# Prompt attention in a two-layer decoder step: pairs of heads from large and small query blocks alternate

### Which function is being tuned?

```python
def mla_attend(q_lat, q_rope, ckv, kr, q_pos, k_pos):
    s = (jnp.einsum('bqhr,bkr->bhqk', q_lat, ckv)
         + jnp.einsum('bqhp,bkp->bhqk', q_rope, kr)).astype(jnp.float32) * SM_SCALE
    s = jnp.where(k_pos[None, None, None, :] <= q_pos[None, None, :, None], s, -jnp.inf)
    p = jax.nn.softmax(s, axis=-1).astype(ckv.dtype)
    return jnp.einsum('bhqk,bkr->bqhr', p, ckv)
# prompt: 512 queries in four blocks of 128, 8 heads, causal: block qb sees qb + 1 blocks of 128 keys
...
    yc = jnp.einsum('bthr,rhv->bthv', o_lat, w_uv).reshape(bsz, t, MLA_HEADS * V_HEAD)
    y = jnp.einsum('btm,md->btd', jnp.concatenate([ya, yb, yc], axis=-1), w_out)
```

### Which lines change?

The 16 pairs of heads are taken in another order. Before, it was four pairs of block 0, four of block 1, four of block 2, four of block 3. After, it is a pair of block 3 (four key blocks), then one of block 0 (one key block), four times over, then a pair of block 2 and one of block 1, four times over. The blocks' outputs collect in banks 5, 6, 5, 6 (blocks 3, 0, 2, 1), and are copied out in that order. `ql_copy` and `qr_copy` move from steps 2 and 3 to steps 9 and 11. The first quarter of the output projection, before tile by tile from 0 to 3, takes tiles 3 and 0 first (bank 7) and 1 and 2 later (bank 5); the scores of the new sample keys, which also use bank 7, wait for the first of its two residual additions.

```diff
+        BLOCKS = [3, 2, 1, 0]
+        PAIR_AT = [(qb, j) for two in (BLOCKS[0::3], BLOCKS[1:3]) for j in range(4) for qb in two]
+        O_BANK = {qb: 5 + k % 2 for k, qb in enumerate([3, 0, 2, 1])}
+        LAST_PAIR = {qb: max(k for k in range(16) if PAIR_AT[k][0] == qb) for qb in BLOCKS}
+        DONE = sorted(BLOCKS, key=lambda qb: LAST_PAIR[qb])
+        def block_head(i):
+            qb, j = PAIR_AT[i // 2]
+            return qb, 2 * j + i % 2
+        def o_copied(qb):
+            return DONE.index(qb) + 1
...
                 for i in range(4 * NH):
-                    qb, h = i // NH, i % NH
+                    qb, h = block_head(i)
...
-                    if h == 5 and qb > 0:
-                        ot_copy(qb - 1)
-                    if i == 2:
+                    for qb in DONE[:2]:
+                        if i == 2 * LAST_PAIR[qb] + 6:
+                            ot_copy(qb)
+                    if i == 9:
                         ql_copy()
-                    if i == 3:
+                    if i == 11:
                         qr_copy()
...
-                    qb, j = k // 4, k % 4
-                    if j == 0 and qb >= 2:
-                        pe.wait_ge(ot_taken, count(l, ot_taken, qb - 1))
+                    qb, j = PAIR_AT[k]
+                    if j == 0 and qb in (1, 2):
+                        pe.wait_ge(ot_taken, count(l, ot_taken, o_copied(qb - 1 if qb == 1 else 3)))
...
-                pe.wait_ge(ot_taken, count(l, ot_taken, 3))
-                mix_first(0, range(4))
+                pe.wait_ge(ql_taken, count(l, ql_taken, 1))
+                mix_first(3, range(4))
                 weigh_two(2 * NH - 1)
-                mix_first(0, range(4, KC))
-                mix_first(1)
+                mix_first(3, range(4, KC))
+                mix_first(0).then_inc(y0_made, 1)
...
                 def score_new():
-                    pe.wait_ge(ql_taken, count(l, ql_taken, 1))
+                    pe.wait_ge(y0_taken, count(l, y0_taken, 1))
```

More of the change, by code:

```diff
@@ L775, in ot_copy @@
                 def ot_copy(qb):
-                    act.wait_ge(pv_made, count(l, pv_made, 4 * qb + 4))
-                    act.activation(catT[:, 4:8, P * qb:P * qb + P], v3(PS[:, 5 + qb % 2, :], 4), ACT.Copy).then_inc(ot_taken, 1)
+                    act.wait_ge(pv_made, count(l, pv_made, LAST_PAIR[qb] + 1))
+                    act.activation(catT[:, 4:8, P * qb:P * qb + P], v3(PS[:, O_BANK[qb], :], 4), ACT.Copy).then_inc(ot_taken, 1)
                 def p_scale(i):
-                    qb, h = i // NH, i % NH
+                    qb, h = block_head(i)
                     act.wait_ge(rl_ready, count(l, rl_ready, i + 1))
@@ L803, in _ @@
                         p_scale(i - 1)
-                    if h == 5 and qb > 0:
-                        ot_copy(qb - 1)
-                    if i == 2:
+                    for qb in DONE[:2]:
+                        if i == 2 * LAST_PAIR[qb] + 6:
+                            ot_copy(qb)
+                    if i == 9:
                         ql_copy()
-                    if i == 3:
+                    if i == 11:
                         qr_copy()
                 p_scale(4 * NH - 1)
-                ot_copy(3)
+                ot_copy(DONE[2])
+                ot_copy(DONE[3])
                 def exp_d(n):
@@ L1129, in pt_copy @@
                 def pt_copy(i):
-                    n = i // NH + 1
+                    n = block_head(i)[0] + 1
                     dve.wait_ge(pt_made, count(l, pt_made, i + 1))
@@ L1202, in residual_first @@
                     dve.wait_ge(y0_made, count(l, y0_made, k + 1))
-                    dve.scalar_tensor_tensor(out=X[:, 2 * k:2 * k + 2, 0:256], in0=X[:, 2 * k:2 * k + 2, 0:256], scalar=ALPHA,
-                                             in1=v3(PS[:, 5 - k, :], 2), op0=ALU.mult, op1=ALU.add).then_inc(y0_taken, 1)
+                    two = (X[:, 0:4:3, 0:256], X[:, 1:3, 0:256])[k]
+                    dve.scalar_tensor_tensor(out=two, in0=two, scalar=ALPHA, in1=v3(PS[:, (7, 5)[k], :], 2), op0=ALU.mult, op1=ALU.add
+                                             ).then_inc(y0_taken, 1)
                 for u in range(4):
@@ L1650, in turn_p @@
                         pe.wait_ge(pt_taken, count(l, pt_taken, i - 1))
-                    for j in range(i // NH + 1):
+                    for j in range(block_head(i)[0] + 1):
                         ins = pe.transpose(PS[:, 3 + i % 2, P * j:P * j + P], SP2[:, i % 5, P * j:P * j + P], ident)
@@ L1663, in weigh_two @@
                             h = 2 * j + q
-                            ins = pe.matmul(PS[64 * q:64 * q + 64, 5 + qb % 2, P * j:P * j + P], V[:, b, VH * h:VH * h + VH],
+                            ins = pe.matmul(PS[64 * q:64 * q + 64, O_BANK[qb], P * j:P * j + P], V[:, b, VH * h:VH * h + VH],
                                             PT2[:, 2 * (k % 2) + q, P * b:P * b + P], start=(b == 0), stop=(b == qb))
@@ L1681, in _, with mix_first @@
                 pe.wait_ge(v_act, count(l, v_act, 2))
+                def mix_first(t, steps=range(KC)):
+                    for c in steps:
+                        if c == 4:
+                            pe.wait_ge(ot_taken, count(l, ot_taken, o_copied(t)))
+                        ins = pe.matmul(PS[:, 5 + 2 * (t % 3 == 0), 256 * (t // 2):256 * (t // 2) + 256], catT[:, c, cols(t)], v3(w_outs[0], KC)[:, c, :],
+                                        start=(c == 0), stop=(c == KC - 1))
+                    return ins
                 for i in range(4 * NH):
@@ L1772, in _ @@
                 pe.wait_ge(ot_taken, count(l, ot_taken, 4))
-                mix_first(2)
-                mix_first(3)
+                mix_first(1)
+                mix_first(2).then_inc(y0_made, 1)
                 for n in range(1, HALVES):
```

### What did one profiled run look like?

The page is one execution under the profiler, slowest core; times in us unless marked ns, Lnnn a source line. Parts: engine busy times, 40 slices in busy tenths (PEclk is TensorE's granted clock), DMA queues, the critical chain, the costliest instruction groups (busy, mean ns, idle before and its releaser), DMA issues.

```text
span 1221.0 us, 20126 instructions
## 1 busy us (share of the span) xinstructions
PE 1120.1 (92%) x8142; PEld 847.6 (69%) x8142; DVE 540.4 (44%) x1178; ACT 320.6 (26%) x664; POOL 115.3 (9%) x123
## 2 busy tenths in 40 slices
PE   6999999999999999999399999999999999999940
PEld 6877666665876888888287766666578678888830
DVE  0347357677247211111574726767725541111128
ACT  1232475243211111111121336814331111111110
POOL 0000011122002200000300000113200230000030
PEclk9999979999999999999699999999999999999975
DMA  9692052367505899998740003425651289999853
GB/s 340 206 356 63 22 166 89 109 215 247 203 1 209 274 371 364 364 371 304 276 143 29 1 10 98 144 87 190 242 221 58 79 301 351 368 362 366 323 201 117
DMA packets 72165, 251.52 MB, mean 206 GB/s; under 512 B 9392, under 2 KB 27676, under 8 KB 60828
## 3 DMA queue, kind: packets, MB, share of 16 engines
q1 hardware_dynamic: 55804, 189.40, 43.0%
q0 software_dynamic: 16288, 61.09, 14.9%
HBM read 201.77 MB, written 52.49 MB: 208 GB/s over the span
## 4 chain that ended last, share of the span: by engine, by line
PE 83%; DVE 7%; DMA 5%; ACT 2%; issue 2%; POOL 0%; SPq 0%; DVEq 0%; ACTq 0%
PE PS L1949 19%; PE PS L1552 13%; PE PS L1956 9%; PE PS L1831 6%; PE PS L1714 4%; PE PS L1502 4%; PE PS L1644 3%; PE PS L1749 3%; PE PS L1941 2%; DMA ring<-in_cache,idx_i 2%; PE PS L1603 2%; PE PS L1664 2%; PE PS L1691 2%; PE PS L1732 2%; PE PS L1885 1%
## 5 line engine op out<-in xcount | busy, mean ns | idle before, releaser
L1949 PEld LDWEIGHTS PS<-arena,ring 128*128 128x128 f32 x2048 | 233.4, 192 | 17.1 <-issue 17.1
L1949 PE MATMUL PS<-arena,ring 128*128 128x128 f32 x2048 | 234.1, 275 | 1.8 <-DVE arena L1398 1.7
L1552 PE MATMUL PS<-xt_mem,ring 128*128 128x288 f32 x640 | 157.6, 407 | 0.0
L1552 PEld LDWEIGHTS PS<-xt_mem,ring 128*128 128x128 f32 x640 | 120.8, 190 | 35.9 <-issue 3.2
L1956 PE MATMUL PS<-ring,arena 128*128 128x512 f32 x256 | 114.8, 592 | 0.0
L1421 DVE TENSOR_TENSOR arena<-arena,PS 128x256 f32<-128x256 f32 x32 | 13.5, 421 | 219.2 <-ACT arena L899 219.2
L615 POOL DMA_INDIRECT ring<-in_cache,idx_i x48 | 45.5, 948 | 455.5 <-PE PS L1552 262.9
L1165 DVE STREAM_TRANSPOSE arena<-ring 128x1280 f32<-128x1280 f32 x48 | 70.4, 1494 | 29.8 <-DMA ring<-in_cache,idx_i 25.6
L899 ACT ACTIVATE arena<-PS 128x256 f32<-128x256 f32 x32 | 12.3, 383 | 260.2 <-PE PS L1949 260.2
L1956 PEld LDWEIGHTS PS<-ring,arena 128*128 128x128 f32 x256 | 46.4, 191 | 46.9 <-issue 46.9
L1427 DVE COPY arena<-PS 128x512 f32<-128x512 f32 x32 | 22.1, 691 | 88.7 <-PE PS L1956 88.7
(11 more groups left out here) (331 smaller groups left out, 1566.3 us busy)
## 6 DMA issues: line engine op xcount, KB each, us to landing
ring<-in_w_gate SPq DMA_DIRECT2D x32, 1024.0 KB, 6.9
ring<-in_w_up SPq DMA_DIRECT2D x32, 1024.0 KB, 9.1
ring<-in_w_down SPq DMA_DIRECT2D x32, 1024.0 KB, 8.6
ys<-arena SPq DMA_DIRECT2D x32, 512.0 KB, 8.9
arena<-xs SPq DMA_DIRECT2D x30, 512.0 KB, 9.2
ring<-in_w_in SPq DMA_DIRECT2D x12, 1024.0 KB, 12.5
xs<-zero SPq DMA_DIRECT2D x1, 12288.0 KB, 41.6
ys<-zero SPq DMA_DIRECT2D x1, 4096.0 KB, 51.4
```

Of the source, the lines that this page charges most:

```text
L1552: ins = pe.matmul(PS[:, bank, 0:n], w[:, c, P * j:P * j + P], xT[:, c, lo:lo + n], start=(c == 0), stop=(c == KC - 1))
L1949: ins = pe.matmul(PS[:, 2 + q, C * n:C * n + C], w[:, c, P * (n % 2):P * (n % 2) + P], XET[:, q, c, :], start=(c == 0), stop=(c == KC - 1))
```

### What were the times without the change?

| | before |
|---|---|
| time, median of 3 runs | 1232.85 us (1225.66 to 1234.56) |
| the profiled execution: its own time | 1222.81 us |
| the profiled execution: its span | 1221.0 us |
| TensorE matmul busy | 1120.1 us (92%) |
| VectorE busy | 540.4 us (44%) |
| ScalarE busy | 320.6 us (26%) |
| granted TensorE clock, mean | 0.966 of full |
| TensorE's share of the chain that ended last | 83% |

### What happened to the run time?

New time over old: 0.9935, so faster.

| | before | after |
|---|---|---|
| time, median of 20 runs each, taken together | 1229.65 us (1222.83 to 1237.88) | 1222.14 us (1218.31 to 1227.5) |
| the profiled execution: its own time | 1222.81 us | 1218.31 us |
| the profiled execution: its span | 1221.0 us | 1216.5 us |
| TensorE matmul busy | 1120.1 us | 1114.0 us |
| VectorE busy, ScalarE busy | 540.4, 320.6 us | 540.9, 320.5 us |

The ratio after to before is 0.9935, 95% interval 0.9917 to 0.9952: faster by 0.65%, or 8.0 us of 1229.65 (5.9 to 10.2); the two medians lie 7.5 us apart.

A forecast was written before the change was run, and what follows sets the result against it. TensorE was taken to bound the kernel, except in block 0, where it waits for ScalarE. Gains of 2.5 + 2.5 us (schedule, two layers) and 3.6 us (clock) sum to 8.6 us, giving 1224 us, range 1215 to 1233.

The forecast's parts named there:

- schedule term: Attention, both layers: alternating four key blocks with one covers ScalarE's chain in the short blocks; about 2.5 us saved per layer.
- dense rate: Late blocks of attention: 3.60 us from one pair's values to the next, 0.45 us per head and key block.
- slower outcome: Attention: late copies cost 0.5 us at 16 pairs, two layers; clock falls in both, 5.4 us; about 1240 us; over 1% slower: 0.06.
- clock term: Layer 0's attention: denser work keeps the clock up, saving 5.4 us at two chances in three, 3.6 us on average.
- the tile order, bank 7's new wait and the later cache gathers: Output projection and gathers: cost nothing; residual addition precedes the scores needing the bank, gathers start before attention ends.

### Why the time fell, and where the prediction was right and wrong

The main cause: before, TensorE's clock often drops from 2.4 to 1.2 GHz for 10 to 14 us behind the small steps of block 0, the query block with one key block per head, and with the new order it didn't in any trace. One such fall makes a layer's attention take 51.1 to 52.3 us in place of 46.9. It happened in 4 of 8 traced layers in the old order, in 2 of 2 when ScalarE's steps in block 0 were made longer, in none of 2 when dummy matmuls filled the waits, and in none of 8 in the new order. The times of whole executions agree: 19 of the 67 executions of the kernel before lie above 1233.5 us, and none of the 22 of the changed kernel, whose highest is 1227.5. So do their clocks: an execution of before spends 98.8 us at half clock on average (47 executions, by their mean granted clocks), one of the changed kernel 75.2 us (22). The old order with dummy matmuls in the waits spends 76.4 us (10 executions), nearly as few.

**The total, 8.6 us, was near the measured 8.0 us, but two errors offset each other in it.**

**The schedule term, 2.5 us per layer, was wrong, in sign too.** The prediction took the 11 us between 36 us of dense work and the 46.9 us of attention, and put 2 to 3 us of it down to short blocks that wait for ScalarE. It forecast 5.0 us from that over two layers. At full clock the new order takes 47.4 us and the old one 46.9, so the change costs 0.5 us per layer, 1.0 us in all. The failed step is that a low rate in block 0 was read as time to be won: the list of waits has only 1.1 us of idle TensorE in that stretch before, and 1.0 us after. A small pair of heads took 2.15 us before, and only 0.35 us of that was a wait. Taken in turn, a large and a small pair save about that wait (5.63 us, and 3.82 + 2.15 = 5.97 us apart), but the new order has waits of its own, 0.25 us ahead of the transposes of a large head and 0.34 us near the end, and 0.4 us per layer more of busy time that no run explains. The dense rate was read too low as well: 3.60 us was the step from a pair with three key blocks to one with four; between two pairs with four it is 3.82 us, or 0.48 us per head and key block. The 80 of them then come to 38 us, and 9 us are left between, not 11.

The slower outcome that the prediction named, about 1240 us, isn't the sum of its own terms: 0.5 us at 16 pairs in two layers is 16 us, and with 5.4 us for the clock it would be about 1254 us. Neither came: the waits of the new order are 1.0 us per layer, and the clock didn't fall.

**The clock term had the right mechanism and the wrong size.** It was 5.4 us at two chances in three, in layer 0 alone, or 3.6 us. It treated the one trace as the rule: layer 0 always falls, layer 1 never. A second trace of the kernel before has no fall in attention in either layer, and the old order fell in layer 1 with the copies of the sample's queries moved. With the new order in layer 1 alone, an execution had 86.9 us at half clock in place of 98.8, and with it in layer 0 alone 89.7: both layers had something to give back. Over all executions the change takes 23.6 us of half clock away. A long fall of 13.7 us cost 5.4 us (52.30 less 46.89), or 0.40 us per us at half clock, and over the 47 executions of before the span grows by 0.42 us with each. So the clock gave back about 9.4 us, an estimate from these numbers, where the prediction had 3.6.

**The sum.** 9.4 us from the clock less 1.0 us for the schedule is 8.4 us, beside 8.0 measured (5.9 to 10.2): no gain is left for the schedule. That the forecast of 8.6 us came so near is luck: the schedule term was 6.0 us too high (5.0 forecast, 1.0 the other way measured), and the clock term about 5.8 us too low. The median before was also 3.2 us lower over 20 runs than over the 3 that the forecast started from.

**What stays open.** The traces alone account for less. Long falls in half of the layers, at 4.8 us (51.7 on average less 46.9), and 1.0 us off for the schedule leave 3.8 us. Behind the scores of the new sample keys a short fall, 1.7 us, turned up in 7 of 8 layers with the old order and tile order, and in 4 of 8 with the new (and in none of 4 with the waits filled or in descending order); over two layers that is 1.3 us more, together 5.1 us. The clocks of the executions say that the falls before were more frequent or longer than in these traces; where, no trace shows. Why the short fall should be rarer wasn't tried. As a cross-check, with 5.4 us off for the long fall and 1.7 us for each short one, the spans of before come to 1213.9 and 1215.0 us, and the three of the changed kernel (none, four and three short falls) to 1216.5, 1214.6 and 1214.8 us: without the falls it is no faster.

**Right:** that the tile order, bank 7's new wait and the later cache gathers cost nothing. TensorE's wait of 0.51 us for VectorE ahead of the first scores of the sample's attention, 5.9 us after the last values, is there before and after alike, and no wait of TensorE for bank 7 or the gathers is listed there. VectorE has a new one, 3.9 us for a cache gather in layer 1, but it holds nobody up on TensorE.

### What carries over to other kernels?

A low rate in one stage isn't idle time: read the list of waits of the busiest engine there first. Here it held 1.1 us, and the interleaving won none of it on balance. Sparse small steps can still cost more in the dense work behind them than in themselves, through the clock: 0.9 us of waits in block 0 went ahead of falls that cost about 5 us. Work that filled the waits avoided that here, even work without a use. One trace shows one draw of the clock: before a fall is priced, look at a second trace, or at the times and mean granted clocks of many executions.

### What did the runs show of the hardware?

With the same kernel and the same two waits of TensorE in block 0 (0.54 us, then 0.34 or 0.35 us), the clock fell in layer 0, soon after 162 us, in one execution and not in another. In the 4 us from 158 us on, at full clock in both, TensorE was busy for 3.27 us in the trace with the fall, first line, and for 3.46 us in the trace without, second line.

```profile
158.00:162.00 4.00, 3.27 (x25) 2.53 (x24) 1.77 (x15) 3.78 (x14) 0.00 (x0) 1.00 0.47 176
```

```profile
158.00:162.00 4.00, 3.46 (x28) 2.89 (x27) 1.84 (x14) 3.78 (x15) 0.00 (x0) 1.00 0.48 190
```

The Trainium skill describes such a difference between runs for the rise of the clock at a kernel's start ("TensorE: Matmul & The Clock Gate", Part 1, "What's actually happening" and the note on the warm-up budget there): the activity monitor runs freely and isn't aligned to the kernel, so the same kernel varies from run to run. These two traces agree that it varies, for a fall in the middle of a kernel; that the alignment is the reason, no run here shows.

Once the clock had dropped behind block 0 it stayed down through dense work: in the kernel with the copies moved, TensorE was busy for all of 10.00 us at 0.50. The long falls in attention lasted 10.2 to 17.1 us, and the shortest falls 3.4 us, with a cost of 1.7 us each where one was measured.

In the same 4 us of layer 0, at full clock, TensorE had been busy for 4.00 us in each of the three traces of the changed kernel and with the waits filled, and the clock stayed up; with block 0 sparser it had been busy for 2.49 us, and the clock fell.
